# A chunked scan's triangular inverse in blocks of 32 instead of 64, and its read-out masks on GpSimd

## The diff under test

The levels below the top one work on the four diagonal blocks of 32x32 that the 128 partitions hold, in four strips of 32 partitions, so that their tiles are half as wide. The top level joins two blocks of 32 in each direction, and the last transposes write straight into the inverse. The column sums (`end`) are taken in four strips of 32 outputs instead of two of 64. VectorE masks only the half of the grams that the triangular system needs; the read-out half is copied unmasked by ScalarE (`take_raw`) and masked in place by GpSimd (`mask_reads`). On VectorE the second state update (`advance(1)`) stands before the second grams instead of behind level 2, and on TensorE the second `update` stands before the second `gram`. GpSimd's zeroing of a DRAM tensor is spread over the steps.

```diff
+    by_block = lambda m: np.concatenate([m[b:b + BK, b:b + BK] for b in range(0, C, BK)], 0)
     n = 1
-    while n < C:
+    while n < BK:
         up = (i[:, None] // (2 * n) == i[None, :] // (2 * n)) & (i[:, None] // n != i[None, :] // n)
-        levels.append(np.concatenate([(up & before[1 - z]).astype(np.float32) for z in range(NZ)], 0))
+        levels.append(np.concatenate([by_block((up & before[1 - z]).astype(np.float32)) for z in range(NZ)], 0))
         n *= 2
...
+        strip4 = [slice(BK * s, BK * s + BK) for s in range(P // BK)]
+        own = [slice(BK * (s % 2), BK * (s % 2) + BK) for s in range(P // BK)]
+        narrow = lambda b: ps[:, b, 0:CH * BK].rearrange("p (h c) -> p h c", c=BK)
+        FROM, TO = (0, 3), (1, 2)
...
+                def mask_reads(i, j):
+
+                    for z in reversed(range(NZ)):
+                        reads = G[par_of(i)][:, j, z, :, 0:C]
+                        pool.wait_ge(raw_done, outs_before(i) * 4 + (2 * j + 2 - z))
+                        pool.tensor_tensor(reads, reads, mask[:, z, 0:C].unsqueeze(1).broadcast_to([P, CH, C]), ALU.mult
+                                           ).then_inc(masked, 1)
+
+                free = [(b, c) for b in range(min(BLOCKS), NB) for c in range(D // CW)] if layer == 0 else []
+                cleared = 0
+                for i in range(PAIRS):
+                    for j in range(PAIR if i >= SILENT else 0):
+                        mask_reads(i, j)
+                    if layer == 0 and i == 0:
+                        load_tables()
...
+                    def take_raw(j):
+                        if i < SILENT:
+                            return
+                        for z in reversed(range(NZ)):
+                            act.wait_ge(*((g_ps, i * 4 + 2 * j + 2) if z else (g_done, i * 4 + 2 * j + 1)))
+                            grams = ps[:, 2 * z:2 * z + 2, :].rearrange("p b (h n) -> p (b h) n", n=P)
+                            act.activation(G[par][:, j, z, :, 0:C], grams[:, :, 0:C], ACT.Copy).then_inc(raw_done, 1)
+
                     def take_t(l, j):
                         act.wait_ge(t_ps, i * (TOP * PAIR) + (at_step(l, j) + 1))
-                        act.activation(T[:, j], bank(2 + j), ACT.Copy).then_inc(t_done, 1)
+                        act.activation(T[:, j], narrow(2 + j), ACT.Copy).then_inc(t_done, 1)
+
+                    def take_top(j):
+                        act.wait_ge(t_ps, i * (TOP * PAIR) + (at_step(TOP, j) + 1))
+                        act.activation(inv[par][strip4[3], j, :, 0:BK], narrow(2 + j)[strip4[3]], ACT.Copy
+                                       ).then_inc(top1_done, 1)
...
                         take_x(1)
+                    if ahead:
+                        take_raw(0)
+                    if behind:
                         take_u(1)
                     if ahead:
                         end()
+                        take_raw(1)
                     if behind:
                         take_out(1)
                     for l in range(1, TOP if ahead else 0):
                         for j in range(PAIR):
                             take_t(l, j)
+                    for j in range(PAIR if ahead else 0):
+                        take_top(j)
...
                             dve.wait_ge(g_ps, i * 4 + (2 * j + z + 1))
                             grams = ps[:, 2 * z:2 * z + 2, :].rearrange("p b (h n) -> p (b h) n", n=P)
-                            dve.tensor_tensor(G[par][:, j, z], grams,
-                                              mask[:, z, :].unsqueeze(1).broadcast_to([P, CH, P]), ALU.mult)
-                            dve.copy_predicated(TT1[half[z], j],
-                                                turned0[half[z]].bitcast(I32).unsqueeze(1).broadcast_to([C, CH, C]),
-                                                grams[half[z], :, C:P]).then_inc(g_done, 1)
+                            if z == 1 and i >= SILENT:
+                                dve.wait_ge(raw_done, outs_before(i) * 4 + (2 * j + 1))
+                            dve.tensor_tensor(G[par][:, j, z, :, C:P], grams[:, :, C:P],
+                                              mask[:, z, C:P].unsqueeze(1).broadcast_to([P, CH, C]), ALU.mult)
+                            for s in (2 * z, 2 * z + 1):
+                                keep = turned0[strip4[s]].bitcast(I32).unsqueeze(1).broadcast_to([BK, CH, BK])
+                                taken = dve.copy_predicated(TT1[strip4[s], j], keep,
+                                                            grams[strip4[s], :, C + BK * (s % 2):C + BK * (s % 2) + BK])
+                            taken.then_inc(g_done, 1)
 
                     def first_level(j):
                         dve.wait_ge(g_done, i * 4 + (2 * j + 2))
@@ -1647,21 +1696,28 @@
                         dve.wait_ge(y_ps, i * (TOP * PAIR) + (at_step(l, j) + 1))
                         if l == 1:
                             dve.copy_predicated(Ym1[:, j],
-                                                levels[:, l, :].bitcast(I32).unsqueeze(1).broadcast_to([P, CH, C]),
-                                                bank(j)).then_inc(ym_done, 1)
-                            return
-                        dve.tensor_tensor(Ym[:, j], bank(j),
-                                          levels[:, l, :].unsqueeze(1).broadcast_to([P, CH, C]), ALU.mult
-                                          ).then_inc(ym_done, 1)
+                                                levels[:, l, :].bitcast(I32).unsqueeze(1).broadcast_to([P, CH, BK]),
+                                                narrow(j)).then_inc(ym_done, 1)
+                        elif l < TOP:
+                            dve.tensor_tensor(Ym[:, j], narrow(j),
+                                              levels[:, l, :].unsqueeze(1).broadcast_to([P, CH, BK]), ALU.mult
+                                              ).then_inc(ym_done, 1)
+                        else:
+                            dve.tensor_copy(Ym[:, j], narrow(j)).then_inc(ym_done, 1)
 
                     def turn_t(l, j):
                         dve.wait_ge(t_done, i * ((TOP - 1) * PAIR) + (at_step(l, j) + 1))
-                        dve.transpose(TT[:, j], T[:, j]).then_inc(tt_done, 1)
+                        if l < TOP - 1:
+                            dve.transpose(TT[:, j], T[:, j]).then_inc(tt_done, 1)
+                            return
+                        for s, rows_of in enumerate(strip4):
+                            turned = dve.transpose(inv[par][rows_of, j, :, own[s]], T[rows_of, j])
+                        turned.then_inc(tt_done, 1)
 
                     def take_top(j):
                         dve.wait_ge(t_ps, i * (TOP * PAIR) + (at_step(TOP, j) + 1))
                         dve.wait_ge(tt_done, i * ((TOP - 1) * PAIR) + (at_step(TOP - 1, j) + 1))
-                        dve.tensor_tensor(inv[par][:, j], bank(2 + j), TT[:, j], ALU.add).then_inc(top_done, 1)
+                        dve.tensor_copy(inv[par][strip4[0], j, :, BK:C], narrow(2 + j)[strip4[0]]).then_inc(top_done, 1)
...
                         first_level(0)
+                    if behind:
+                        advance(1)
+                    if ahead:
                         take_g(1)
                         first_level(1)
-                    if behind and not ahead:
-                        advance(1)
                     for l in range(1, LEVELS if ahead else 0):
                         for j in range(PAIR):
                             take_y(l, j)
@@ -1694,14 +1751,12 @@
                                 turn_t(l, j)
                             else:
                                 take_top(j)
-                        if l == 2 and behind:
-                            advance(1)
...
                     def end():
                         for j in range(PAIR):
                             for h in range(CH):
-                                for z in range(NZ):
-                                    mm = pe.matmul(ps[half[1 - z], bX, j * CH + h:j * CH + h + 1],
-                                                   lw[half[z], j, h * HD:(h + 1) * HD], ones[half[z], :],
-                                                   start=True, stop=True)
+                                for s in range(4):
+                                    z, at = 1 - s // 2, h * HD + BK * (s % 2)
+                                    mm = pe.matmul(ps[strip4[s], bX, j * CH + h:j * CH + h + 1],
+                                                   lw[half[z], j, at:at + BK], ones[half[z], :], start=True, stop=True)
                         mm.then_inc(ends, 1)
...
                         if j == 1:
                             pe.wait_ge(g_done, i * 4 + 2)
+                            pe.wait_ge(raw_done, outs_before(i) * 4 + (2 if i >= SILENT else 0))
...
                             pe.wait_ge(t1_done, i * PAIR + (j + 1))
                             pe.wait_ge(g_done, k * 4)
```

(75 more changed lines are left out.)

## What the kernel has to compute

```python
def wkv7_scan(state0, r, w, k, v, a, b, reverse, emit):
    ...
    def step(S, inp):
        r_t, w_t, k_t, v_t, a_t, b_t = inp
        sa = jnp.einsum('bhvk,bhk->bhv', S, a_t)
        S = S * w_t[:, :, None, :] + sa[..., None] * b_t[:, :, None, :] + v_t[..., None] * k_t[:, :, None, :]
        y = jnp.einsum('bhvk,bhk->bhv', S, r_t) if emit else None
        return S, y

    S, ys = lax.scan(step, state0, xs, reverse=reverse)
    return S, (jnp.moveaxis(ys, 0, 1) if emit else None)
```

## Where the time went without the edit

| what | value |
|---|---|
| median of three runs | 4762.15 us (4761.56 to 4767.82) |
| the profiled execution's own time | 4760.44 us |
| its span | 4758.6 us |
| TensorE busy over the span | 4037.3 us, 85% |
| VectorE busy | 2174.2 us, 46% |
| ScalarE busy | 1195.0 us, 25% |
| GpSimd busy | 509.4 us, 11% |
| stretch 1030 to 1580 us (the scan of the first layer): TensorE, VectorE, ScalarE | 473.87, 325.22, 156.67 us of 550 |
| granted clock of TensorE in that stretch | 0.95 |
| stretch 3340 to 3880 us (the scan of the second layer): TensorE, VectorE, ScalarE | 466.16, 319.47, 151.27 us of 540 |
| granted clock in that stretch | 0.93 |
| one step: the last column sums in one piece begin at 1151.13 us, those of the next step at 1203.21 us | 52.08 us |
| the levels of that step: first product at 1161.48 us, first cumulative sum behind them at 1184.29 us | 22.81 us |

### One profiled run, no edit

The page is one execution under the profiler, slowest core; times in us unless marked ns, Lnnn a source line. Parts: engine busy times, 40 slices in busy tenths (PEclk is TensorE's granted clock), DMA queues, the critical chain, the costliest instruction groups (busy, mean ns, idle before and its releaser), DMA issues. The chain is left out here.

```text
span 4758.6 us, 90001 instructions
## 1 busy us (share of the span) xinstructions
PE 4037.3 (85%) x38594; PEld 2387.5 (50%) x38594; DVE 2174.2 (46%) x2888; ACT 1195.0 (25%) x1971; POOL 509.4 (11%) x522
## 2 busy tenths in 40 slices
PE   4997979979999795999959979799689979588892
PEld 1443536658888353444324445466578865333340
DVE  1566337756666543111116754477466655310014
ACT  0221127732322110000012211377223222000001
POOL 0232310001000100000003423100000000000001
PEclk7999969989999897999979989899799989699996
DMA  8466440023232755998977764400322223688995
GB/s 337 145 193 204 135 112 22 25 89 117 92 119 71 283 232 227 401 404 354 395 312 210 225 199 139 103 26 18 125 60 65 86 94 126 258 369 364 403 427 227
DMA packets 250854, 927.52 MB, mean 195 GB/s; under 512 B 36916, under 2 KB 100340, under 8 KB 221824
## 3 DMA queue, kind: packets, MB, share of 16 engines
q1 hardware_dynamic: 204312, 751.07, 42.4%
q0 software_dynamic: 28704, 117.20, 8.6%
q10 hardware_dynamic: 17480, 53.95, 2.9%
HBM read 717.07 MB, written 165.77 MB: 186 GB/s over the span
## 5 line engine op out<-in xcount | busy, mean ns | idle before, releaser
L855 PE MATMUL ps<-w,hT 128*128 128x480 f32 (+3 forms) x2240 | 874.7, 550 | 1.4 <-ACT hT L641 1.4
L2693 PE MATMUL ps<-w,xT 128*32 128x512 f32 (+2 forms) x3104 | 674.2, 618 | 69.6 <-DMA w<-in_e_w 64.6
L855 PEld LDWEIGHTS ps<-w,hT 128*128 128x128 f32 x2240 | 430.9, 196 | 424.4 <-issue 401.4
L2636 DVE TENSOR_TENSOR sg<-sg,ps 128x512 f32<-128x512 f32 x46 | 31.6, 688 | 981.6 <-ACT sg L2424 981.6
L2693 PEld LDWEIGHTS ps<-w,xT 128*32 128x32 f32 (+2 forms) x3104 | 239.9, 138 | 465.2 <-issue 452.4
L1167 DVE TENSOR_REDUCE nm<-ps 128x1 f32<-128x1280 f32 (+1 forms) x216 | 295.9, 1370 | 136.3 <-PE ps L1258 136.3
L2693 PE MATMUL ps<-w,hT 128*32 128x512 f32 (+2 forms) x1552 | 324.9, 594 | 3.5 <-ACT hT L2415 3.5
L1258 PE MATMUL ps<-KT,qs 32*128 32x512 f32 (+3 forms) x1200 | 281.4, 586 | 49.8 <-DMA ident<-in_k_ident 23.5
L1125 ACT ACTIVATE work<-ps,nm 128x1280 f32<-128x1280 f32 (+1 forms) x216 | 265.8, 1231 | 96.6 <-DVE nm L1167 92.4
L2169 PE MATMUL ps<-w_out,yT 128*128 128x512 f32 x576 | 257.1, 605 | 14.8 <-ACT yT L2009 14.8
L619 ACT ACTIVATE po<-ps 128x480 f32<-128x480 f32 (+3 forms) x140 | 75.0, 538 | 623.1 <-PE ps L855 617.3
(11 more groups left out here) (332 smaller groups left out, 5322.9 us busy)
## 6 DMA issues: line engine op xcount, KB each, us to landing
w<-in_e_w SPq DMA_DIRECT2D x192, 2048.0 KB, 20.2
wt<-in_w_mod SPq DMA_DIRECT2D x8, 3072.0 KB, 24.8
w_mod<-in_w_mod POOLq DMA_DIRECT2D x3, 8192.0 KB, 30.3
s_ye<-yo ACTq DMA_DIRECT2D x46, 512.0 KB, 10.7
w<-in_w_in SPq DMA_DIRECT2D x12, 1920.0 KB, 16.1
ra<-s_scan SPq DMA_DIRECT2D x160, 128.0 KB, 2.8
kb<-s_scan SPq DMA_DIRECT2D x160, 128.0 KB, 2.9
s_ye<-zero POOLq DMA_DIRECT2D x68, 256.0 KB, 3.4
```

Source lines behind the costliest of these rows:

```text
L855: mm = pe.matmul(ps[:, c, a - c0:b - c0], hT[i % 2][:, t, :], w[:, c, t, a - c0:b - c0], start=(t == 0), stop=(t == DT - 1))
L2693: mm = pe.matmul(ps[lo:hi, bank, :], xs[:, t, lo:hi], w[p % 3][:, t, cols], start=(t == 0), stop=(t == nt - 1), skip_group_check=len(tiles ...
```

## Expected

It took weight loads, overlapping across strips of the array, to bound TensorE's records in the levels. Savings of 4.0 + 1.4 + 0.2, about 5.6 us a step, 112 us in all, gave 4650 us, range 4580 to 4790.

## On the chip

Slower: a run takes 6.1% more time than it did.

The changed kernel takes 5055.68 us (median of 4 runs, 5044.14 to 5058.62) against 4763.47 us; the ratio is 1.0608, with a 95% interval of 1.0588 to 1.0627. The profiled execution took 5044.14 us. The change is 292 us slower.

A forecast was written before the change was run, and what follows sets the result against it.

The forecast's parts named there:

- the price of a level: TensorE in the levels: 12 ns a record, 0.8 us for 64, so a level falls from 4.10 to about 3.1 us.
- A record of 32x32 costs about 12 ns: TensorE in the levels: weight loads of 32 columns, overlapping in strips, bring a record from about 30 ns to 12 ns.
- The rival, 30 ns as a floor for each record, 5050 us: Each record costs 30 ns whatever its size; 512 + 64 more a step give 5050 us; slower in all 0.25.
- Halved operations between the products: VectorE and ScalarE operations between the levels' products halve; with cheaper records, 1.0 us for each of four levels.
- The state update out of the levels, and the column sums, 1.4 + 0.2 us a step: State update moves beside the second grams, idle 1.51 us goes; with column sums, gains 1.4 + 0.2 us a step.
- Four small transposes at about 2 us more: At the end of the blocks, four small transposes instead of one cost about 2 us, eating the narrower top level's saving.
- A falling clock as a smaller loss: A clock that falls under the thinner products would take back part of the gain; no size given.

## Review

### Why the prediction was wrong

The main cause is the supply of instructions to TensorE, not the products. A record is one pass of a float32 matmul, half of it; the levels used 512 more records a step and the column sums 64 more, each with its weight load. TensorE's instructions came in packets of 16 KB, blocks of 256 instructions or 128 records with their loads. It ran empty every 127 or 128 records, in the middle of loops without a wait, and one such pause ended 3.75 us after the other in the median. Of the 152 pauses of over 0.7 us in the scans, 150 ended 1.1 to 1.7 us after a block had landed. The pauses in the levels add up to 317.8 us in the changed kernel and 6.3 us in the kernel before; the loss is 292 us. With the levels alone put back to 64x64 the kernel took 4744.04 us. With 128 nearly empty matmul records added to each of four levels of the kernel before, it took 5036.75 us in a single run, some 100 us of it new pauses of the same kind, 127 records from one to the next where they were counted; 10 wide records added instead brought no pause. With the products of the levels in the changed kernel cut to one record each, by reading half of each operand, it took 4754.01 us, with as many records as before the change.

The step of the prediction that failed is the price of a level. It reckoned 12 ns for a record, 0.8 us for 64 of them and so "about 3.1 us of TensorE" for a level, and put the supply of the instructions at nothing. A level has 256 records, two blocks: from 1288.33 to 1295.80 us, 255 records took 7.47 us. The levels of a step rose from 22.7 to 35.5 us, where the prediction had them fall by 4.0 for the narrower products alone.

Point by point:

- **A record of 32x32 costs about 12 ns: right while there are instructions.** The first 127 took 1.63 us, the column sums 128 in 1.24 us. The kernel before hid the limit: its 128 records of about 30 ns made a level of 4.10 us, just longer than one block of instructions takes.
- **The rival, 30 ns as a floor for each record, 5050 us: nearly the right time, by luck.** The limit is not that of a record but of a block of instructions: 3.75 us over 128 records is 29 ns in the mean, 10 to 13 ns while they run and then a pause. That this equals the 30 ns of the records before looks like chance: with half as many outputs in a strip, 128 column sums took 1.24 us where 58 had taken 1.83. The rival's sum was also short: 576 records of 30 ns are 17.3 us a step and not 16, about 5075 us.
- **Halved operations between the products: right, but worth nothing here.** A copy by ScalarE fell from 0.60 to 0.38 us and a transpose by VectorE from 0.71 to 0.45, but the wait for the next block is longer than the chain through them: with one record for each product, two levels in which no pause fell took 1.98 and 3.16 us.
- **The state update out of the levels, and the column sums, 1.4 + 0.2 us a step: right in sign.** All parts but the blocks of 32, together, gave 4744.04 us, a ratio of 0.9955; 32 us were forecast, and 21.9 us came. Which of the parts gave it was not taken apart.
- **Four small transposes at about 2 us more: right.** The eight of a step took 3.60 us where two took 1.42 before.
- **A falling clock as a smaller loss: right.** The granted clock in the first scan fell from 0.95 to 0.71, and the first cumulative sums behind the levels rose from 1.99 to 3.46 us; the rest of a step grew by 1.8 us, about 37 us in all. The low clock came with the blocks of 32: with the levels alone put back it was 0.94. It is not the main cause: with one record for each product it was 0.75, and the kernel took 4754.01 us. Whether the pauses or the thin products lower it was not separated.

The Trainium skill tells of these blocks in "Runtime: NRT & Kernel Launch", section "Instruction fetch mechanics": instructions come in blocks of 16 KiB, 256 instructions, while the current one runs. The 127 or 128 records between pauses and the 90 more packets agree. It also says that the fetch is hidden because instructions are issued more slowly than they arrive; the 317.8 us of pauses show that this fails for narrow matmuls on TensorE, and the measurement decides.

### What to carry to other kernels

Before cutting matmuls into more and smaller tiles, count the instructions per microsecond: here 128 float32 records with their weight loads per 3.75 us in the median was all that TensorE was given, so a tile that saves array time saves nothing once the records of a block take less than about 29 ns each in the mean. Idle time of the "issue" kind in the middle of an unrolled loop, at a fixed distance in instructions, is the sign of it, and the packets of the instruction queue in the DMA view of a quiet stretch confirm it. What helped here was fewer instructions: wider tiles (4744.04 us) or one pass instead of two (4754.01 us). A short burst can run faster, on the instructions that are already there: 128 column sums in 1.24 us.

### What the hardware showed that was not expected

- Column sums with 32 outputs a strip ran at 1.24 us for 128 records, under 10 ns each, against 1.83 us for 58 with 64 outputs. The Trainium skill, in "TensorE: Matmul & The Clock Gate", section "Wait — 56ns, not 53.3ns?", gives a floor of about 25 ns from start to start; in four strips of the array the trace is far below it, and the measurement decides.
- A block's own packet took about 1.0 us in the median, but the blocks came 3.75 us apart. In the scans of the changed kernel TensorE went on 1.4 us after a landing, and the next packet started about 1.25 us after that (medians): with the transfer, some 3.6 us a round. It looks as if a block is asked for only when the one before is begun; the trace does not show what asks for it.
- The interval varies beside other DMA traffic. In the step shown, from 1267.75 us on, three pauses ended 5.39, 3.34 and 4.67 us apart while DMA moved 318, 177 and 160 GB/s; the next four 3.56 to 3.84 us apart, with at most 5 GB/s. Apart from the first step of each layer, the levels took 35.5 to 37.6 us in the first layer and 33.5 to 35.0 in the second, where no tensor is zeroed at the same time. That the traffic is the reason was not tested.
- Half of the pauses gone did not bring the clock back: with one record for a product the waits for "issue" in the levels fell from 317.8 to 161.0 us, and the granted clock in the first scan rose only from 0.71 to 0.75; in the step shown the sums right behind the levels still ran at 0.50, the lower of the two levels.
